# A hybrid encoder layer on one core: attention modulation as columns, x from PSUM straight into fp32r parts, the other modulation rows within the projection

## The chip, the cores and the metric

One core of one Trainium2 chip runs the whole layer in one launch. The metric is the device time of one execution in microseconds (us). TensorE (PE) does matrix products from SBUF into PSUM; VectorE (DVE), ScalarE (ACT) and GpSimd (POOL) do the elementwise work; SyncE (SP), ACT and POOL issue DMAs. The engines run side by side and wait for each other through semaphores that the kernel sets by hand.

## The reference, cut to what matters

```python
# x: 1 x 2048 x 1024, c: 1 x 1024, all float32
mod = silu(c) @ w_ada + b_ada                       # w_ada: 1024 x 6144
sh_a, sc_a, gt_a, sh_f, sc_f, gt_f = split(mod, 6)
h = rms_norm(x, g_pre_attn) * (1.0 + sc_a) + sh_a
dq, dk, dv, fq, fk, fv, f_logit = split(h @ w_in)   # 6 x 512 columns and 8
# rotary on dq, dk; differential attention (4 heads of 2 x 64, v of 128)
log_f = log_sigmoid(f_logit + b_forget); F = cumsum(log_f)
# forgetting attention (8 heads of 64) with F[q] - F[k] added to the scores
mixed = concat(diff_out, fox_out) @ w_out
x = x + gt_a * rms_norm(mixed, g_post_attn)
h = rms_norm(x, g_pre_ffn) * (1.0 + sc_f) + sh_f
x = x + gt_f * rms_norm(moe(h), g_post_ffn)         # 32 experts, top 2
```

The change touches `mod`, the first `h`, and the stretch of `h @ w_in`.

## The kernel before

The layer is a chain of stages, each a block in which every engine has its own list of instructions; a stage begins when all engines have finished the one before. The stages are `modulate`, `split`, `project`, `attend` for "diff" and for "fox", `merge`, `route`, `experts` and `combine`. P = 128, KT = 8 slices of the width 1024, BANK = 512 (one PSUM bank of float32), S = 2048 tokens, CH = 4 chunks of 512 tokens.

`modulate` (line 103). c goes through Silu and is widened to `cwide` (128 equal columns per slice), so that a product gives a modulation row copied over all 128 partitions. w_ada comes in 12 pieces of 512 columns (2 MB each, two buffers, SP's queue), each with its piece of b_ada. For piece n PE makes 8 fp32 products (L248, two passes each), DVE adds the bias and finishes the row (L299 to L311). Pieces 0 to 3 are shift and scale of the attention part: PE turns them by transposes into columns one by one (L258), which DVE copies to `attn_shift` and `attn_gain` (L318, L320). Pieces 4 to 11 are the four rows for later stages, and after each of them PE transposes four chunks of x (`turn_x`, L238). x is loaded by ACT's queue in four groups of 2 MB, the first two after w_ada's first pieces; ACT squares the 16 tiles (L217) and takes the root (L220), DVE multiplies by the reciprocal (L326). From PSUM the transposed chunks go to hT with gain and shift, even ones by ACT (L225), odd ones by DVE (L335). At the end SP stores the four finished rows to DRAM (L196).

`split` (line 341). ACT rounds hT to h_hi (fp32r, L351), DVE subtracts for h_lo (L357). hT stands in SBUF until then.

`project` (line 360). A product in nearly full precision is three fp32r products (`hi_lo_products`, L421: hi x hi, hi x lo, lo x hi; 24 matmuls of 128x512 for one chunk). First the forget weights (8 columns, padded with zeros) are loaded by SP (L458, L459), rounded (ACT L538) and subtracted (DVE L598); PE makes four chunks into the four `acc` banks. For each chunk DVE adds the bias (L610) and, with ACT's Exp and Ln (L543, L545), makes log sigmoid and the running sum (L612 to L621). PE may start unit 0 when the bias of the fourth chunk is added. Then come eight units (diff 0 to 3, fox 0 to 3), the last unit of each kind outside the loop. A unit has 12 steps: n = 0 to 3 make q, 4 to 7 k, 8 to 11 v, a chunk of 512 tokens each. In a diff unit ACT copies q and k to `raw` (L566), PE rotates (L495, one step late), POOL and DVE do the rotary parts (L450, L641, L645), ACT rounds (L578), DVE subtracts (L627). In a fox unit ACT rounds from `acc` (L570) and DVE subtracts (L652). For v, ACT copies, PE transposes one step late (`turn_v`, L506), DVE copies to `full` (L662), SP stores. The weights of the three parts share one buffer `w_raw`: POOL loads the next when DVE has split the last (L406, L593); the loads and splits are spread over steps 0, 4, 8 (load) and 3, 7, 11 (split).

The order of ACT's list at the start of `project` is: forget weights, weights of part 0 and 1, Exp and Ln of all four chunks, then unit 0. DVE's is the same.

## Time and profile before

| | |
|---|---|
| median of 3 runs | 3352.43 us (3344.67 to 3354.24) |
| the profiled execution | 3349.52 us, its span 3347.6 us |
| mean granted clock of TensorE | 0.938 of full speed |
| busy: PE, DVE, ACT, POOL | 87%, 36%, 27%, 6% |
| three products of `project` (L421) | 329.4 + 313.7 + 313.2 us, 800 matmuls each |
| first product of `modulate`, of `project` | at 33.46, at 182.02 us |

Times in the rows are microseconds from the start of the span. PE is a matmul, PEld a weight load, which overlaps matmuls. A row "start us, us" of the timeline merges like instructions; in brackets stands how long the engine had been idle before and who released it. A busy PE is not a PE at its peak: at a granted clock of 0.50 (1.2 GHz) the same matmuls take twice as long as at 1.00 (2.4 GHz).

### The profile page before, as it was taken

The page shows a single profiled execution, that of the slowest core. Times are in us where ns is not written, and L with a number is a line of the kernel's source. Part 1 is how long each engine was busy: PE and PEld are TensorE (multiplying, and loading weights), DVE is VectorE, ACT ScalarE, POOL GpSimd, SP SyncE. Part 2 cuts the span into 40 slices and gives each one's busy share as a digit, 9 for nine tenths or more (in the row PEclk, how much of TensorE's full clock was granted, in tenths as well). Part 3 has the DMA queues.
Part 4 walks back from the last instruction along what each step waited for, and adds up shares of the span by engine and source line. Part 5 has one row for each costly group of instructions (what it writes and reads, how often), then busy time and mean ns, then how long its engine had stood idle before and what let it go on. Part 6 is the DMA issues. An engine that isn't in the chain of part 4 may idle for free. (4 is left out here: it accounts for less than half of the span.)

```text
span 3347.6 us, 43156 instructions
## 1 busy us (share of the span) xinstructions
PE 2919.6 (87%) x13535; PEld 2036.5 (61%) x13537; DVE 1212.5 (36%) x2830; ACT 914.6 (27%) x1637; POOL 209.7 (6%) x299
## 2 busy tenths in 40 slices
PE   5779999996999999999978994898989798899990
PEld 2457778884777789889867873443444344444440
DVE  2433231111897866756644555000000000000007
ACT  2321121111666654444443430000001000011104
POOL 0011110000000000000000000010101010011011
PEclk9989999997999999999989995998999899999995
DMA  8412223325333322322023324556564555644527
GB/s 293 170 64 97 92 88 107 105 100 158 90 100 93 84 71 85 85 76 81 25 72 112 111 84 175 227 202 249 200 236 179 227 227 234 238 161 177 199 83 301
DMA packets 128817, 481.78 MB, mean 144 GB/s; under 512 B 18236, under 2 KB 34652, under 8 KB 115104
## 3 DMA queue, kind: packets, MB, share of 16 engines
q1 hardware_dynamic: 105392, 389.57, 33.1%
q0 software_dynamic: 21168, 81.96, 6.7%
q10 hardware_dynamic: 2112, 8.39, 0.6%
q8 instruction: 82, 1.34, 0.2%
q14 instruction: 63, 0.52, 0.1%
HBM read 388.03 MB, written 91.83 MB: 143 GB/s over the span
## 5 line engine op out<-in xcount | busy, mean ns | idle before, releaser
L421 PE MATMUL prj_acc<-h_hi,prj_w_hi 128*128 128x512 f32 x800 | 329.4, 412 | 40.6 <-DVE prj_w_lo L598 30.3
L1614 PE MATMUL ex_yp<-ex_weights,ex_hidT 128*128 x752 | 358.0, 632 | 1.7 <-DVE ex_hidT L1683 1.7
L1590 PE MATMUL ex_gp<-ex_weights,ex_xT 128*128 x752 | 333.1, 596 | 1.8 <-ACT ex_xT L1648 1.8
L1597 PE MATMUL ex_up<-ex_weights,ex_xT 128*128 x752 | 330.5, 592 | 0.0
L421 PE MATMUL prj_acc<-h_hi,prj_w_lo 128*128 128x512 f32 x800 | 313.7, 392 | 0.0
L421 PE MATMUL prj_acc<-h_lo,prj_w_hi 128*128 128x512 f32 x800 | 313.2, 391 | 0.0
L880 PEld LDWEIGHTS fox_value<-unit_v,fox_probT 128*128 128x128 f32 x2176 | 271.7, 193 | 16.3 <-ACT fox_probT L910 6.1
L880 PE MATMUL fox_value<-unit_v,fox_probT 128*128 128x64 f32 x2176 | 276.8, 271 | 3.0 <-ACT fox_probT L910 2.6
L1614 PEld LDWEIGHTS ex_yp<-ex_weights,ex_hidT 128*128 128x128 f32 x752 | 150.9, 207 | 176.7 <-issue 176.7
L1590 PEld LDWEIGHTS ex_gp<-ex_weights,ex_xT 128*128 128x128 f32 x752 | 143.7, 191 | 182.9 <-issue 182.9
L1597 PEld LDWEIGHTS ex_up<-ex_weights,ex_xT 128*128 128x128 f32 x752 | 139.8, 191 | 157.8 <-issue 157.8
L1688 DVE COPY ex_y<-ex_yp 128x512 f32<-128x512 f32 x47 | 32.5, 692 | 474.3 <-PE ex_yp L1614 474.3
L421 PEld LDWEIGHTS prj_acc<-h_hi,prj_w_hi 128*128 128x128 f32 x800 | 151.4, 189 | 79.7 <-DVE prj_w_lo L598 30.6
L1648 ACT ACTIVATE ex_xT<-ex_ext 128x512 f32<-128x512 f32 x96 | 53.9, 596 | 500.7 <-PE ex_ext L1572 500.7
L900 ACT ACTIVATE fox_prob<-fox_prob,fox_low 128x128 f32<-128x128 f32 (+15 forms) x128 | 153.6, 1200 | 115.1 <-DVE fox_low L945 114.9
L846 PE MATMUL diff_score<-unit_k_both,unit_q_hi 128*128 128x512 f32 (+2 forms) x320 | 146.1, 457 | 38.5 <-DMA unit_v<-v_d 31.1
L900 ACT ACTIVATE diff_prob<-diff_prob,diff_low 128x128 f32<-128x128 f32 (+15 forms) x128 | 153.9, 1202 | 82.8 <-DVE diff_prob L949 81.3
L421 PEld LDWEIGHTS prj_acc<-h_lo,prj_w_hi 128*128 128x128 f32 x800 | 151.5, 189 | 37.7 <-issue 7.7
L421 PEld LDWEIGHTS prj_acc<-h_hi,prj_w_lo 128*128 128x128 f32 x800 | 151.3, 189 | 32.7
L869 PE MATMUL fox_tposed<-consts_sb,fox_prob 128*128 128x128 f32 x1088 | 163.9, 275 | 0.1
L880 PE MATMUL diff_value<-unit_v,diff_probT 128*128 128x128 f32 x1088 | 153.2, 283 | 7.2 <-ACT diff_probT L910 7.2
L945 DVE CUSTOM_DVE_ANT_0 fox_prob<-fox_score,unit_negf,fox_low 128x512 f32<-128x512 f32 (+3 forms) x192 | 124.8, 650 | 88.7 <-PE fox_score L847 51.0
(260 smaller groups left out, 4186.1 us busy)
## 6 DMA issues: line engine op xcount, KB each, us to landing
ex_weights<-in_w_gate SPq DMA_DIRECT2D x32, 2048.0 KB, 12.8
ex_weights<-in_w_up SPq DMA_DIRECT2D x32, 2048.0 KB, 18.2
ex_weights<-in_w_down SPq DMA_DIRECT2D x32, 2048.0 KB, 8.8
mod_w_ada<-in_w_ada SPq DMA_DIRECT2D x12, 2048.0 KB, 7.8
prj_w_raw<-in_w_in POOLq DMA_DIRECT2D x24, 512.0 KB, 4.6
unit_q_hi<-q_hi_d SPq DMA_DIRECT2D x32, 384.0 KB, 4.7
unit_q_lo<-q_lo_d SPq DMA_DIRECT2D x32, 384.0 KB, 5.1
mod_xs<-in_x ACTq DMA_DIRECT2D x4, 2048.0 KB, 11.8
```

Of the source, the lines that this page charges most:

```text
L421: mm = pe.matmul(bank, a_[:, k, :], b_[:, k, rhs_cols], start=(k == 0 and a_ is w_hi[w] and b_ is h_hi), stop=(k == KT - 1 and a_ is w_lo[w]))
L846: pe.matmul(sp_[n % SCORE_BANKS][:, 0:wide], q_hi[b][m][:, rows], k_both[b][m][:, cols], start=True, stop=False)
L869: mm = pe.transpose(tp_[g % TURN_BANKS][:, (k % TPB) * P:(k % TPB + 1) * P], prob[ring(i, m)][:, k * P:(k + 1) * P], t.ident)
L880: mm = pe.matmul(o, probT[n % 3][:, k, :], v[b][:, k * P + cols.start:k * P + cols.stop], start=(k == 0), stop=(k == i))
L900: act.activation(prob[r][:, 0:(i + 1) * P], prob[r][:, 0:(i + 1) * P], ACT.Exp, scale=-1.0, bias=low[:, r, chunks(i) - 1:chunks(i)], accum ...
L945: ins = dve.tensor_tensor_reduce(out=prob[r][:, c * BANK:c * BANK + wd], in0=sp_[n % SCORE_BANKS][:, 0:wd], in1=negf[m][:, c * BANK:c * BA ...
L1590: mm = pe.matmul(gp[:, :], xT[:, k, :], weight(slot, W_GATE, F, k, 0, F), start=(k == 0), stop=(k == KT - 1))
L1597: mm = pe.matmul(up[:, :], xT[:, k, :], weight(slot, W_UP, F, k, 0, F), start=(k == 0), stop=(k == KT - 1))
L1614: mm = pe.matmul(yp[h][:, :], hidT[:, k, :], weight(slot, W_DOWN, D, k, h * BANK, BANK), start=(k == 0), stop=(k == FT - 1))
L1648: act.activation(xT[:, h * TPB:(h + 1) * TPB, :], xtp[h][:, :].rearrange("p (b n) -> p b n", n=P), ACT.Copy).then_inc(s["x_copied"], 1)
L1688: dve.tensor_copy(y[:, BANK:], yp[1][:, :]).then_inc(s["y_copied_v"], 1)
```

## The change

It does three things.

The columns: sh_a and sc_a are made first, directly as columns. w_ada's first 2048 columns come in 8 slices of 128 rows (1 MB each, two buffers), and each slice is the stationary operand of 16 products with one column of `cact`, accumulated in one bank. x is loaded by POOL's queue in four groups over three buffers; squares, root and multiplication go group by group, the fourth between chunks 15 and 16. Constants, biases and small inputs are loaded behind the second slice.

The chunks: `split` and hT are gone. Of each transposed chunk ACT makes `full` (two buffers), h_hi is rounded by DVE (even) or ACT (odd), h_lo is subtracted by DVE. The forget weights are loaded at the end of this stage.

The rows: the other four rows (16 pieces of 256 columns) are made in the steps of the fox units, whose loop is unrolled: DVE multiplies and adds up over the 8 slices, PE adds up over the partitions, DVE copies, SP stores; at the end bias and gain are applied to all four at once. In the forget part all four biases are added first, into four buffers.

```diff
-        w_ada = [p.sb(f"w_ada{i}", [P, KT, BANK]) for i in range(RING)]
-        xs = p.sb("xs", [P, TB, D])
+        w_ada = [p.sb(f"w_ada{i}", [P, 2 * D]) for i in range(RING)]
+        xs = [p.sb(f"xs{i}", [P, TPB, D]) for i in range(GRINGS)]
+        full = [p.sb(f"full{i}", [P, BANK]) for i in range(NF)]
...
@@ modulate, SP
+                for k in range(KT):
+                    if k >= RING:
+                        sp.wait_ge(s_mod, k - RING + 1)
+                    sp.dma_start(w_ada[k % RING][:, :], a["w_ada"][0, k * P:(k + 1) * P, 0:2 * D]).then_inc(s_w[k % RING], 16)
+                    if k == 1:
+                        sp.dma_start(t.consts[:, :], a["consts"]).then_inc(s_small, 16)
...
+                        sp.dma_start(bcol[:, :], a["b_ada"][:, 0:2 * D].rearrange("a (k p) -> p (a k)", p=P),
+                                     allow_slow_non_contiguous=True).then_inc(s_small, 16)
...
@@ modulate, ACT
+                def fill(g):
+                    act.wait_ge(s_xt, g + 1)
+                    if g >= NF:
+                        act.wait_ge(s_lo, g - NF + 1)
+                    k = g % KT
+                    act.activation(full[g % NF][:, :], xtp[g % NX][:, :], ACT.Identity,
+                                   scale=t.attn_gain[:, k:k + 1], bias=t.attn_shift[:, k:k + 1]).then_inc(s_full, 1)
+                    if g % 2:
+                        act.wait_ge(s_full, g + 1)
+                        act.activation(chunk(t.h_hi, g), full[g % NF][:, :], ACT.Copy).then_inc(s_hia, 1)
...
@@ modulate, PE
+                for k in range(KT):
+                    pe.wait_ge(s_w[k % RING], 16 * (k // RING + 1))
+                    for j in range(2 * KT):
+                        mm = pe.matmul(colp[:, j:j + 1], w_ada[k % RING][:, j * P:(j + 1) * P], t.cact[:, k:k + 1],
+                                       start=(k == 0 and j == 0), stop=(k == KT - 1 and j == 2 * KT - 1), skip_group_check=True)
+                    mm.then_inc(s_mod, 1)
...
+                for g in range(NCH):
+                    turn_x(g)
...
@@ modulate, DVE
+                for g in range(NCH):
+                    if g == 2 * KT:
+                        for tg in range(GRINGS, NG):
+                            normalise(tg)
+                    hi_part(g)
+                    if g:
+                        lo_part(g - 1)
...
@@ project
+        def piece_at(kind, u, n, late=0):
+            q, odd = divmod(u * NPROJ + n - late, 2) if kind == "fox" else (0, 0)
+            return q if odd and 0 <= q < NPIECE else None
...
@@ project, POOL
+                        q = piece_at(kind, u, n + 1)
+                        if q is not None:
+                            if q < 2:
+                                pool.wait_ge(s["roped"], UNITS * NQK)
+                            else:
+                                pool.wait_ge(s["piece_summed"], q - 1)
...
@@ project, PE
+                        if n < CH:
+                            pe.wait_ge(s["forget_biased"], n + 1)
                         if n == 0:
-                            pe.wait_ge(s["forget_dve"], 2 + FSTEPS * (CH - 1))
...
+                        q = piece_at(kind, u, n, late=1)
+                        if q is not None:
+                            pe.wait_ge(s["piece_summed"], q + 1)
+                            pe.wait_ge(s["piece_copied"], q)
+                            pe.matmul(modp[:, :], add_up[:, :], part_sum[q % 2], start=True, stop=True).then_inc(s["piece_product"], 1)
...
@@ project, DVE
                 for c in range(CH):
-                    zc, ec = z[c % 2][:, :], ez[c % 2][:, :]
+                    dve.wait_ge(s["forget_product"], c + 1)
+                    dve.tensor_scalar(z[c][:, :], acc[c][0:H, :], t.bforget[:, 0:1], None, ALU.add).then_inc(s["forget_biased"], 1)
+                for c in range(CH):
+                    zc, ec = z[c][:, :], ez[c % 2]
...
+                def sum_piece(q):
+                    dve.wait_ge(s_piece[q % 2], 16 * (q // 2 + 1))
...
+                    for k in range(KT):
+                        if k == 0:
+                            ins = dve.tensor_scalar(part_sum[q % 2], piece[q % 2][:, k, :], t.cact[:, k:k + 1], None, ALU.mult)
+                        else:
+                            ins = dve.scalar_tensor_tensor(out=part_sum[q % 2], in0=piece[q % 2][:, k, :], scalar=t.cact[:, k:k + 1],
+                                                           in1=part_sum[q % 2], op0=ALU.mult, op1=ALU.add)
...
+                        q = piece_at(kind, u, n)
+                        if q is not None:
+                            sum_piece(q)
+                        q = piece_at(kind, u, n, late=2)
+                        if q is not None:
+                            copy_row(q)
...
+                        if final_step(kind, u, n, NPROJ - 2):
+                            finish_rows()
```

## Rows read from the trace of the kernel before

**Rows 1.** Windows: stretch, us, busy PE, PEld, DVE, ACT, POOL (x); PEclk, DMA, GB/s.

```profile
34.00:76.00 42.00, 34.00 (x80) 13.98 (x78) 6.85 (x23) 17.41 (x30) 0.00 (x0) 1.00 0.75 274
76.00:154.00 78.00, 71.54 (x259) 38.85 (x258) 33.14 (x51) 12.49 (x17) 0.00 (x0) 0.98 0.59 209
10.00:28.00 18.00, 0.00 (x0) 0.00 (x0) 1.84 (x9) 0.00 (x0) 0.00 (x0) 1.00 1.01 382
182.00:206.40 24.40, 24.38 (x96) 19.65 (x96) 8.49 (x12) 9.29 (x10) 3.95 (x5) 0.90 0.44 151
2048.00:2068.00 20.00, 17.07 (x61) 14.18 (x62) 14.56 (x63) 0.00 (x0) 0.00 (x0) 0.50 0.00 0
```

**Rows 2.** Timeline of PE (start, us, line): a modulation product, and one after an idle.

```profile
76.38 7.13 PE L248 MATMUL mod_modp<-mod_w_ada,mod_cwide 128*128 128x512 f32 x16
...
98.01 8.83 PE L248 MATMUL mod_modp<-mod_w_ada,mod_cwide 128*128 128x512 f32 x16 [4.13 <-DMA mod_b_ada<-in_b_ada]
```

**Rows 3.** Timeline of PE: the router's products of two tiles.

```profile
2004.15 1.98 PE L1170 MATMUL mrg_rtp<-mrg_w_router_sb,mrg_h2T 128*128 128x36 f32 x16 [2.46 <-ACT mrg_h2T L1215]
...
2012.90 3.63 PE L1170 MATMUL mrg_rtp<-mrg_w_router_sb,mrg_h2T 128*128 128x36 f32 x16 [0.69 <-ACT mrg_h2T L1215]
```

**Rows 4.** DMA issues of the page: queue, count, KB each, median us to landing.

```profile
mod_w_ada<-in_w_ada SPq DMA_DIRECT2D x12, 2048.0 KB, 7.8
...
mod_xs<-in_x ACTq DMA_DIRECT2D x4, 2048.0 KB, 11.8
```

**Rows 5.** Groups of ACT, 27 to 154 us: count, busy us, mean ns, idle before.

```profile
L217 ACT ACTIVATE mod_squares<-mod_xs 128x1024 f32<-128x1024 f32 x16 | 16.9, 1055 | 0.7
L225 ACT ACTIVATE hT<-mod_xtp,attn_shift,attn_gain 128x512 f32<-128x512 f32 x16 | 12.4, 778 | 87.6 <-PE mod_xtp L238 86.9
```

**Rows 6.** Groups of DVE, 43 to 154 us: count, busy us, mean ns.

```profile
L326 DVE TENSOR_SCALAR mod_xs<-mod_xs,mod_rstd 128x1024 f32<-128x1024 f32 x16 | 10.7, 746 | 0.0
...
L303 DVE COPY mod_tmprow<-mod_summed 128x512 f32<-128x512 f32 x2 | 0.9, 428 | 0.1
```

**Rows 7.** Timeline of ACT and DVE: one chunk rounded and subtracted in the projection.

```profile
236.83 0.62 ACT L578 ACTIVATE prj_hi<-prj_full 128x512 fp32r<-128x512 f32 x1
...
238.38 0.69 DVE L627 TENSOR_TENSOR prj_lo<-prj_full,prj_hi 128x512 fp32r<-128x512 f32 x1
```

**Rows 8.** Timeline: the split stage, forget weights, the first product of the projection.

```profile
153.96 14.51 ACT L351 ACTIVATE h_hi<-hT 128x2048 fp32r<-128x2048 f32 x8 [1.91 <-PEq L165]
179.65 1.06 ACT L538 ACTIVATE prj_w_hi<-prj_w_raw 128x1024 fp32r<-128x1024 f32 x1 [11.18 <-DMA prj_w_raw<-in_w_in]
...
182.02 0.79 PE L421 MATMUL prj_acc<-h_hi,prj_w_hi 128*128 128x512 f32 x1 [30.35 <-DVE prj_w_lo L598]
```

**Rows 9.** Timeline: the chain of the first forget chunk, and unit 0's start.

```profile
196.84 0.73 DVE L610 TENSOR_SCALAR prj_z<-prj_acc,bforget 8x512 f32<-8x512 f32 x1
...
200.26 0.63 ACT L545 ACTIVATE prj_ez<-prj_ez 8x512 f32<-8x512 f32 x1
...
201.72 1.21 DVE L621 TENSOR_TENSOR_SCAN prj_z<-prj_scan_ones,prj_ez 8x512 f32<-8x512 f32 x1
...
216.39 0.79 PE L421 MATMUL prj_acc<-h_hi,prj_w_hi 128*128 128x512 f32 x1 [9.98 <-DVE prj_z L610]
...
224.51 0.60 ACT L566 ACTIVATE prj_raw<-prj_acc 128x512 f32<-128x512 f32 x1 [5.05 <-PE prj_acc L421]
...
229.65 1.02 PE L495 MATMUL prj_tposed<-prj_raw,consts_sb 128*128 128x512 f32 x2
```

**Rows 10.** Timeline of DVE in a fox unit; group of a multiply-add of 128x256.

```profile
647.95 0.69 DVE L662 COPY prj_full<-prj_tposed 128x512 f32<-128x512 f32 x1 [5.13 <-PE prj_tposed L506]
...
666.73 0.69 DVE L652 SCALAR_TENSOR_TENSOR prj_lo<-prj_acc,prj_hi 128x512 fp32r<-128x512 f32 x1 [4.67 <-ACT prj_hi L570]
672.25 0.69 DVE L652 SCALAR_TENSOR_TENSOR prj_lo<-prj_acc,prj_hi 128x512 fp32r<-128x512 f32 x1 [4.83 <-ACT prj_hi L570]
...
L964 DVE SCALAR_TENSOR_TENSOR diff_prob<-diff_prob,diff_ratio 128x256 f32<-128x256 f32 x4 | 1.9, 484 | 0.1
```

More of the change, by code:

```diff
@@ L152, in modulate, with chunk @@
         s_dve = p.sem("dve_steps")
-        mod_of = {0: "sh_a", 1: "sc_a", 2: "gt_a", 3: "sh_f", 4: "sc_f", 5: "gt_f"}
-        row = {name: p.sb(name, [P, D]) for name in ROWS}
-        rows = {"sh_a": tmprow, "sc_a": tmprow, "gt_a": row["gate_attn"], "sh_f": row["ffn_shift"],
-                "sc_f": row["ffn_gain"], "gt_f": row["gate_ffn"]}
-        s_rows = p.sem("rows_stored")
-        NSMALL = 12
-        def turned_with(n):
-            each = 4 * KT // (NP - 4)
-            return range((n - 4) * each, (n - 3) * each)
+        NSMALL = 9
+        NG = TB // TPB
+        NCH = NG * KT
+        def chunk(h, g):
+            tg, k = divmod(g, KT)
+            return h[:, k, tg * BANK:(tg + 1) * BANK]
         with nc.Block() as block:
@@ L228, in _ @@
+                for tg in range(GRINGS):
+                    square(tg)
+                act.wait_ge(s_col, 3)
+                for g in range(NCH):
+                    if g == 2 * KT:
+                        for tg in range(GRINGS, NG):
+                            square(tg)
+                    fill(g)
             @block.tensor
@@ L338, in modulate @@
-        p.clear()
-def split(nc, a, t):
-    with ExitStack() as ctx:
-        p = Names(nc, ctx, "spl_")
-        s_hi, s_lo = p.sem("hT_hi"), p.sem("hT_lo")
-        with nc.Block() as block:
-            @block.scalar
-            def _(act):
-                for k in range(KT):
-                    act.activation(t.h_hi[:, k, :], t.hT[:, k, :], ACT.Copy).then_inc(s_hi, 1)
-            @block.vector
-            def _(dve):
-                for k in range(KT):
-                    dve.wait_ge(s_hi, k + 1)
-                    dve.tensor_tensor(t.h_lo[:, k, :], t.hT[:, k, :], t.h_hi[:, k, :].bitcast(F32), ALU.subtract).then_inc(s_lo, 1)
+                for tg in range(GRINGS):
+                    normalise(tg)
@@ L1822, in kernel_program @@
         with ExitStack() as inner:
-            with ExitStack() as first:
-                t.hT = first.enter_context(nc.sbuf_tensor("hT", [P, KT, S], F32, side="right"))
-                modulate(nc, a, t)
-                h = Names(nc, inner)
-                t.h_hi, t.h_lo = (h.sb(n, [P, KT, S], F32R) for n in ("h_hi", "h_lo"))
-                split(nc, a, t)
+            h = Names(nc, inner)
+            t.h_hi, t.h_lo = (h.sb(n, [P, KT, S], F32R) for n in ("h_hi", "h_lo"))
+            t.w_raw = h.sb("w_raw", [P, KT, P])
+            t.s_forget = h.sem("forget_loaded")
+            modulate(nc, a, t)
             project(nc, a, t)
```

349 lines of the change are left out of this document (177 added, 172 removed).

## The prediction

> **What bounds the kernel now.** I read the busy time by stage first, then the timeline of the beginning, then the waits of TensorE. TensorE (PE) is busy 87% of the span, and in the projection its instructions stand almost back to back, so whatever is put on PE there is paid in full. The edits, though, begin where PE is not yet doing the heavy work. In the stretch 34 to 154 us PE is busy nearly all the time, but with twelve products of 128x512 for the modulation rows, of which the attention part needs four [rows 1]. Then PE stands idle for 30.35 us, while ACT and DVE split hT into h_hi and h_lo (14.51 us on ACT, DVE behind it) and the forget weights are loaded and split; the first product of the projection starts at 182.02 [rows 8]. A last hole of 9.98 us lies behind the forget products, where PE waits for the bias add of the fourth chunk [rows 9]. So I need three numbers: when PE starts the forget products in the new order, what becomes of the hole, and what the moved rows cost inside the projection.
>
> **Part 1: the columns.** New: eight slices of w_ada (128 rows x 2048 columns, 1 MB), each with 16 products whose stationary operand is w_ada and whose moving one is a single column. In fp32 each is two weight loads and two matmuls, as it is in the router, where 16 weight loads with 36 moving columns take 1.98 us in one place and 3.63 us in another [rows 3], at the full and at the half clock. Per slice 32 of them: 4.0 or 7.2 us; eight slices 32 or 58 us. With one moving column instead of 36 the end is a little shorter, so I take 7.0 at the half clock (1.2 GHz) and 4.0 at the full one (2.4 GHz). Which of them? The nearest stretch made of weight loads with few moving columns is the routing table: PE is busy 17.07 of 20 us there and the granted clock stays at 0.50 [rows 1]. I take the half clock.
>
> On a rule of the notes: the Trainium skill, page "TensorE: Matmul & The Clock Gate", section "Why this matters for your kernels", says that keeping TensorE busy without a break takes it to the full clock, and its section "LDWEIGHTS (loading the stationary operand)" gives the number of columns divided by 1.2, which is about 107 ns here. By the page this part would be about 27 us of PE work; the trace's routing table speaks against it. The result is rival B, worked out below from rows.
>
> The start is a matter of DMA. A load of 2 MB takes 7.8 us to land alone and 11.8 us when the start is crowded [rows 4]. The first slice is now first in SP's queue and shares the DMA engines with x (6 MB, issued by POOL without waiting for anything, where before ACT's queue held it back). At about 380 GB/s in all [rows 1], half for each queue (my assumption), the first slice lands near 8 us, the second near 13. The small loads (constants, biases, 2048 separate elements of b_ada) now queue behind the second slice and land near 18; the third slice, issued at 15, lands near 23. PE: slices at 8, 15, 23, 30, 37, 44, 51, 58, done at 65. From the third on the loads are hidden by PE. Squares on ACT (12 x 1.2 = 15 us from about 22 us on, the last as the third group of x lands) and normalising on DVE (12 x 0.75) [rows 5, 6] are done by about 44, hidden. Three tiny DVE operations and the first transposes: first chunk ready to be moved at 66.5. Bounds: 50 (full clock, held by 15 MB of DMA at 380 GB/s plus one slice) to 70.
>
> **Part 2: the chunks.** 32 chunks, each: ACT moves PSUM to `full` with scale and shift (0.78 us [rows 5]), DVE (even) or ACT (odd) rounds to h_hi, DVE subtracts for h_lo. ACT per pair: 2 x 0.78 + 0.62 = 2.2 us; DVE per pair: 0.43 + 2 x 0.69 = 1.8 [rows 6, 7]. If these ran freely, 16 x 2.2 = 35 us. But there are only two `full` buffers. The cycle is: fill of an even chunk, its h_hi on DVE (0.43, the next starts after 0.34), the lo of the chunk before (0.69), which frees the buffer for the next fill (0.78), ACT's own h_hi (0.62, overlapped by 0.1), next fill (0.78): 0.34 + 0.69 + 0.78 + 0.52 + 0.78 and four hand-overs of some 0.04 = 3.3 us. 16 pairs: 53 us. Before the third group's chunks (g = 16) both engines turn to the fourth group of x: ACT four squares and a root (5.1 us), then DVE a reciprocal and four multiplications (2.9), only then the h_hi that the loop waits for: +7.2. PE's transposes (1 us per chunk at the half clock at most) are hidden. End at 66.5 + 53 + 7 + 1 for the last lo = 127.7. Bounds for a pair: 2.2 (free) and 3.8 (everything end to end): -17 and +8.
>
> The separate split stage is gone. The forget weights are loaded during the chunks, so from the stage's end only the block change (0.4) and the 2.4 us from ACT's start on them (179.65) to PE's (182.02) remain [rows 8]: PE starts the forget products at 130.5 instead of 182.0. **Gain 51.5 us.** The clock at that start is low in both.
>
> **Part 3: the hole behind the forget products.** The change adds the bias of all four chunks first, so unit 0 may start at once. But ACT and DVE now begin the chain of the first chunk only after the fourth product, and the chain stands in front of everything they do for unit 0. Before, it began with the bias add at 196.84, 14.8 us after PE's start. A link is 0.68 (DVE), Exp, DVE 0.41, a table load and Ln, 0.68, scan 1.2: from 197.61 to 202.93, so 5.4 without the bias [rows 9]. In the old time scale the fourth product ends at 206.4 (216.39 less the idle) and the bias at 207.2; the last Ln ends 207.2 + 3 x 5.4 + 3.3 = 226.7. PE runs products 0 and 1 until 217.3 and then its rotation of chunk 0 waits for ACT's copy until 227.3, 10 us; before, that rotation was at 229.65. The 2.4 us won are given back by the low clock afterwards: product 0, which followed the old hole, took 8.1 us (216.39 to ACT's copy at 224.51) against about 5.4 at the full clock. There is now a low clock in product 2 in its place, after PE has been at the full one. **The hole is moved, not filled: gain 0.** Bounds: 0 and 10.
>
> **Part 4: the rows inside the fox units.** 16 pieces of 256 columns. DVE per piece: one multiplication and seven multiply-adds of 128x256, each waiting for the one before. The nearest row, the same operation on the same shape, is 0.484 us [rows 10], the multiplication by its wider relative 0.35 [rows 6]; 0.35 + 0.04 + 7 x (0.484 + 0.04) = 4.1 us. PE per piece: a product of two passes over 256 columns, 0.45 us, 16 of them, in the path: 7.2. Does the sum hide? In a q or k step DVE is free 0.69 us after the start of its lo (666.73), the next product ends 5.52 - 0.65 us after that start (by the distance to 672.25) [rows 10]: 4.2 us of cover for 4.1, and PE also waits for the copy of the last row behind it (0.35). So 0.3 us each for ten pieces: 3. For the two pieces that begin a unit (q = 6, 12) the load is issued on POOL behind the next weights, whose buffer is freed by DVE only after the sum of the piece before: I estimate 1.7 each, 3.4. In the v steps it doesn't hide at all: in step 9 DVE first waits for the transposes that PE makes in step 10, copies them (start at 647.95, 0.69), and only then sums, while PE, in that same step 10, waits for the sum. That is 0.69 + 4.1 + 0.35 = 5.2 us of standing PE, twice (u = 0, 1), each followed by a low clock; after an idle of 4.13 us the product took 8.83 [rows 2] instead of 7.13, so some 2 us: 14.4. Step 11's sum has the whole next product to hide behind: 0. At the very end two DVE operations of 4x1024 (2 x 1.22) stand before the last v copy and one more store is waited for (0.4): 2.9. Sum: 7.2 + 3 + 3.4 + 14.4 + 2.9 = **30.9 us lost.** Bounds: 13 (no v stall, nothing else) to 45 (each dependent operation at 0.6).
> The fox loop is unrolled, which I cost at nothing: before, no gap shows at its turns beyond the wait for ACT's copy.
>
> **Sum.** 51.5 + 0 - 30.9 = 20.6 us. From the profiled execution's 3349.5 us (span 3347.6 and 1.9 around it): 3329 us. The median of the runs is 2.9 higher; I say 3330. A difference of 0.3% (10 us) is about what a measurement of this kernel can tell from none.
>
> **Rivals.**
> A, as above: 3330. Chance 0.50.
> B, the clock rises during the columns. PE then needs 4.0 us per slice, the ring of two lets a load start only when the slice before the last is done, so about 4.8 per slice, 13 us less in all: 3317. For: PE is busy without a long break. Against: the routing table's 0.50 [rows 1]. Chance 0.20.
> C, the chunks: the two buffers hand over slower than in my chain (3.8 per pair), +8: 3338. Chance 0.12.
> D, the hole is filled, or the two v stalls are less than worked out (the sum is done early): 10 to 13 us less: 3319. Against: the order of the instructions on ACT and DVE. Chance 0.06.
> E, slower than before: DVE's sum is longer than its cover in every step. The price is the excess times 14, and the place is PE's wait for the sum. It takes the remaining gain from a sum of about 4.1 + 20.6 / 14 = 5.6 us on; past an excess of some 4 us the low clock joins (2 us more each), so with 8 us a piece 3330 + 14 x 5.9 = 3413. For: the cover has no reserve. Against: 0.484 is measured with the same operands. Between nothing and this lies a sum of 5 us: 3343. Chance 0.07 for the mild form (within 10 us of before), 0.05 for the full one.
>
> The range: 3309 to 3346 takes in A with its bounds, B, C, D and the mild E. Faster by over 0.3%: 0.46 of A, B's 0.20, 0.10 of C, D's 0.06 = 0.82. Within: the rest of A and C and the mild E, 0.13. Slower: 0.05.
>
> **What the profile would show.** The first product of the projection near 130 us. In the columns PE weight loads 0.22 us apart and a granted clock of 0.50 (A) or 0.11 (B), done by 65. A pair of chunks every 3.3 us. PE idle about 10 us before the rotation of chunk 0, put down to ACT's copy. In the first two fox units an idle of 5 us in step 10 waiting for DVE's sum, and otherwise a few tenths. I am wrong if the chunks run at 2.2 us a pair, if the idle behind the forget products is gone, or if the fox units lengthen by more than 45 us.

## The result, and the profile after

The changed kernel took **3385.19 us** in the median (3383.22 to 3388.59, 4 runs) against 3348.55 for the kernel before (3344.42 to 3354.24, 4 runs): ratio 1.0109 [1.0089, 1.013], slower by 1.1%. The forecast was 3330, and the range ended at 3346. The profiled execution took 3388.59, its span 3386.9 beside 3347.6: 39.3 us more where 20.6 less were expected. By the starts of the same instructions in both traces the difference falls into these stretches:

| stretch | before | after | difference | forecast |
|---|---|---|---|---|
| start to first forget product | 182.0 | 136.6 | -45.4 | -51.5 |
| to the first rounding remainder (lo) of a fox unit | 343.3 | 340.8 | -2.5 | 0 |
| to the last v copy of the projection | 265.2 | 323.8 | +58.6 | +30.9 |
| attention, merge, routing | 1286.3 | 1289.8 | +3.5 | 0 |
| experts, first to last product | 1180.1 | 1204.6 | +24.5 | 0 |
| rest | 90.7 | 91.2 | +0.5 | 0 |

**The columns.** Timeline of PE in the kernel after (start, us, line; idle before and releaser in brackets):

```profile
6.97 13.79 PE L251 MATMUL mod_colp<-cact,mod_w_ada 128*128 128x1 f32 x64 [6.97 <-DMA mod_w_ada<-in_w_ada]
32.13 41.12 PE L251 MATMUL mod_colp<-cact,mod_w_ada 128*128 128x1 f32 x192 [11.38 <-DMA mod_w_ada<-in_w_ada]
```

Two slices take 13.79 us and six 41.12: 6.9 us each, as forecast (7.0). But PE stands for 11.38 us between the second and the third, so that the last product ends at 73 and not at 65. The timeline of SP's queue says why:

```profile
3.63 5.89 SPq L172 DMA_DIRECT2D mod_bcol<-in_b_ada  x1
9.57 15.40 SPq L174 DMA_DIRECT2D subln<-in_g_diff_subln  x1
...
27.16 0.84 SPq L167 DMA_DIRECT2D mod_w_ada<-in_w_ada  x2
```

The third slice was to be issued at 15 us; SP reached it at 27.16, because issuing two of the small loads kept it for 5.89 and 15.40 us. By the Trainium skill, page "Perfetto Trace Analysis", section "DMA Instruction — HWDGE (DVE, Sync)", such a row covers the wait for the descriptor generator, its work and the pushing of the semaphore, not the transfer. The trace agrees: the next issue starts only when the row ends.

How long a weight load lasts, from the view by tile (min/median/max ns): the columns' in the kernel after, then two groups of the router's in the kernel before:

```profile
L251 PEld LDWEIGHTS mod_colp<-cact,mod_w_ada x256: 285/333/338, 6.9 to 72.8; 128*128 128x128 f32 x128
```
```profile
L1170 PEld LDWEIGHTS mrg_rtp<-mrg_w_router_sb,mrg_h2T x16: 186/192/192, 2004.2 to 2005.8; 128*128 128x128 f32 x16
...
L1170 PEld LDWEIGHTS mrg_rtp<-mrg_w_router_sb,mrg_h2T x16: 287/333/333, 2012.9 to 2016.0; 128*128 128x128 f32 x16
```

The granted clock of these two groups reads 1.00 and 0.50. The transposes of x that follow the columns, again from the kernel after, in three stretches:

```profile
L243 PE MATMUL mod_xtp<-consts_sb,mod_xs x14: 421/421/476, 73.7 to 76.5; 128*128 128x128 f32 x14
...
L243 PE MATMUL mod_xtp<-consts_sb,mod_xs x27: 272/273/421, 76.5 to 80.3; 128*128 128x128 f32 x27
...
L243 PE MATMUL mod_xtp<-consts_sb,mod_xs x10: 418/421/474, 86.3 to 89.8; 128*128 128x128 f32 x10
```

And the windows of the kernel after (stretch, us, busy PE, PEld, DVE, ACT, POOL; PEclk, DMA share, GB/s) that bear on the argument:

```profile
50.00:73.00 23.00, 23.00 (x109) 23.00 (x109) 0.00 (x0) 0.00 (x0) 0.00 (x0) 1.00 0.27 92
...
86.20:90.00 3.80, 2.65 (x10) 1.85 (x11) 1.63 (x3) 2.58 (x5) 0.00 (x0) 0.50 0.36 146
...
600.00:680.00 80.00, 65.31 (x268) 52.38 (x267) 31.76 (x64) 9.05 (x13) 5.28 (x6) 0.89 0.40 136
```

The columns' weight loads last 333 ns, as the router's at a granted clock of 0.50 do, and 6.9 us per slice (a load every 0.215 us) is the router's slow case scaled [rows 3]. The row of the granted clock, however, reads 1.00 (2.4 GHz) for this stretch, not the 0.50 that I expected to see. The durations decide against that 1.00. The first transposes behind the columns, up to 76.5, last 421 ns; from then on they last 273, and at 86 to 90 us, where the row does read 0.50, they last 421 again. The row reads 1.00 in the first two of these stretches alike. The kernel before has the same at its start: the products from 33.5 to 37.4 last 999 ns in the median, those from 37.8 to 59.9 last 592, and the row reads 1.00 for both. So TensorE ran at the half clock (1.2 GHz) through the columns and about 3 us beyond, although it was busy without a break from 32.13 on, and the 1.00 of these early windows doesn't show its clock. The price was right, and so was its reason. By the Trainium skill, page "TensorE: Matmul & The Clock Gate", section "LDWEIGHTS (loading the stationary operand)", such a load takes its number of columns divided by 1.2, an estimate of 107 ns; here the trace doesn't agree, neither for the columns (333) nor for the router (192 and 333).

**The chunks.** ACT in the kernel after, timeline, two fills of an even chunk that follow each other:

```profile
78.96 0.78 ACT L213 ACTIVATE mod_full<-mod_xtp,attn_shift,attn_gain 128x512 f32<-128x512 f32 x1 [1.16 <-PE mod_xtp L243]
...
82.22 0.78 ACT L213 ACTIVATE mod_full<-mod_xtp,attn_shift,attn_gain 128x512 f32<-128x512 f32 x1 [1.16 <-DVE h_lo L283]
85.48 0.78 ACT L213 ACTIVATE mod_full<-mod_xtp,attn_shift,attn_gain 128x512 f32<-128x512 f32 x1 [1.15 <-DVE h_lo L283]
```

A pair takes 3.26 us (3.3 forecast), released by DVE's h_lo, the cycle over two buffers that was worked out.

**The first forget product and the hole**, timeline of PE after; they answer to the rows at 182.02 [rows 8] and at 216.39 and 229.65 [rows 9]:

```profile
136.64 0.79 PE L406 MATMUL prj_acc<-h_hi,prj_w_hi 128*128 128x512 f32 x1 [12.74 <-DVE prj_w_lo L623]
...
180.60 2.07 PE L509 MATMUL prj_tposed<-prj_raw,consts_sb 128*128 128x512 f32 x2 [9.49 <-ACT prj_raw L588]
```

The hole has moved from the fourth bias to ACT's copy of chunk 0, with 9.49 us instead of 9.98.

**The fox units.** PE's products for the pieces 2, 4, 6, 8 and 10 (timeline after):

```profile
515.20 0.98 PE L546 MATMUL prj_modp<-prj_rsin,prj_add_up 128*128 128x256 f32 x2 [4.15 <-DVE prj_rsin L672]
...
546.33 1.19 PE L546 MATMUL prj_modp<-prj_rsin,prj_add_up 128*128 128x256 f32 x2 [5.10 <-DVE prj_rsin L672]
...
576.10 0.67 PE L546 MATMUL prj_modp<-prj_rsin,prj_add_up 128*128 128x256 f32 x2 [3.91 <-DVE prj_rsin L672]
...
606.25 1.19 PE L546 MATMUL prj_modp<-prj_rsin,prj_add_up 128*128 128x256 f32 x2 [5.10 <-DVE prj_rsin L672]
...
638.00 1.19 PE L546 MATMUL prj_modp<-prj_rsin,prj_add_up 128*128 128x256 f32 x2 [5.10 <-DVE prj_rsin L672]
```

Those at 546 and 638 are the two v stalls (5.2 forecast). The other three, and two more at 668 and 697, are in q and k steps. The waits view of 470 to 730 us (engine, line, waited for: us in total, times, longest) names the cause:

```profile
PE prj_modp L546 <- DVE prj_rsin L672: 33.6, 13, 5.1
DVE prj_rsin L659 <- DMA prj_cos<-in_w_ada: 19.7, 5, 4.7
```

Five times (pieces 2, 6, 8, 12 and 14) DVE waits for a piece to land, and PE for DVE. The timelines of DVE and of POOL's queue around piece 2:

```profile
499.26 1.20 DVE L615 TENSOR_TENSOR prj_w_lo<-w_raw,prj_w_hi 128x1024 fp32r<-128x1024 f32 x1
...
510.73 0.36 DVE L659 TENSOR_SCALAR prj_rsin<-prj_cos,cact 128x256 f32<-128x256 f32 x1 [3.76 <-DMA prj_cos<-in_w_ada]
```
```profile
501.44 0.88 POOL L391 DMA_DIRECT2D w_raw<-in_w_in  x1 [25.06 <-DVE prj_w_lo L615]
502.31 0.88 POOL L433 DMA_DIRECT2D prj_cos<-in_w_ada  x1
```

POOL stood 25 us at the weight load, which waits for DVE's weight split at 499.26, and the piece's load stood behind it although its buffer was long free. The windows of this stretch, in the kernel before, in the one after and in the looped run below:

```profile
525.30:790.50 265.20, 263.86 (x1189) 217.34 (x1187) 44.50 (x57) 38.40 (x57) 7.95 (x9) 1.00 0.27 95
```
```profile
477.50:801.30 323.80, 287.01 (x1221) 231.92 (x1220) 110.53 (x205) 38.37 (x57) 22.75 (x28) 0.95 0.39 131
```
```profile
478.10:750.70 272.60, 271.19 (x1221) 223.44 (x1219) 109.03 (x203) 38.37 (x57) 22.80 (x28) 1.00 0.45 151
```

Against the kernel before, PE is busy 23.2 us longer and idle 35.4 more. In the looped run PE is busy 7.3 us longer, which is the 16 products (0.46 us each). So 15.8 are matmuls at a lower clock after the seven long stalls (2.3 us each, 2 forecast; in the 13 to 15 us behind each the granted clock reads 0.79 to 0.88), 33.6 the waits, and 1.8 the rest. The finish is enough for that: DVE's last v copy comes 3.0 us after the one before it, where it was 0.9.

**The experts**, whose code is the same. DMA issues of the page (count, KB each, median us to landing), and from the waits view PE's wait for the gathered rows (us, times, longest); first the kernel before, then after:

```profile
ex_weights<-in_w_gate SPq DMA_DIRECT2D x32, 2048.0 KB, 12.8
...
ex_weights<-in_w_down SPq DMA_DIRECT2D x32, 2048.0 KB, 8.8
...
ex_xg<-h_d,ex_ids_now POOLq DMA_INDIRECT x49, 9.4
```
```profile
PE ex_ext L1572 <- DMA ex_xg<-h_d,ex_ids_now: 102.0, 23, 7.9
```
```profile
ex_weights<-in_w_gate SPq DMA_DIRECT2D x32, 2048.0 KB, 13.2
...
ex_weights<-in_w_down SPq DMA_DIRECT2D x32, 2048.0 KB, 9.5
...
ex_xg<-h_d,ex_ids_now POOLq DMA_INDIRECT x49, 11.8
```
```profile
PE ex_ext L1641 <- DMA ex_xg<-h_d,ex_ids_now: 122.7, 29, 8.0
```

All transfers land a little later, and 20.7 us of the 24.5 are PE's waits for the gathered rows. Nothing in these rows says why. The change touches this stage in three indirect ways: tensors lie elsewhere (32 bytes a partition on chip, 16 KB in device memory), other queues were used earlier, and the program is longer, because the fox units are written out.

### The profile page after: what moved, and what is told of

Same layout as the page of the kernel before. It is cut to its first block and busy times, and to the rows that moved or that the text cites. A ratio compares the mean times of both kernels' runs of the same rounds, so it can differ in the third digit from the quotient of the medians.

```text
span 3386.9 us, 43195 instructions
## 1 busy us (share of the span) xinstructions
PE 2924.2 (86%) x13615; PEld 2073.8 (61%) x13617; DVE 1257.4 (37%) x2960; ACT 921.7 (27%) x1664; POOL 230.7 (7%) x324
## 3 DMA queue, kind: packets, MB, share of 16 engines
q0 software_dynamic: 27792, 107.18, 8.8%
## 5 line engine op out<-in xcount | busy, mean ns | idle before, releaser
L406 PE MATMUL prj_acc<-h_hi,prj_w_hi 128*128 128x512 f32 x800 | 336.8, 421 | 12.8 <-DVE prj_w_lo L623 12.7
L1641 PE MATMUL ex_ext<-consts_sb,ex_xg 128*128 128x128 f32 x384 | 68.3, 335 | 122.7 <-DMA ex_xg<-h_d,ex_ids_now 122.7
```

The source lines that it names most:

```text
L406: mm = pe.matmul(bank, a_[:, k, :], b_[:, k, rhs_cols], start=(k == 0 and a_ is w_hi[w] and b_ is h_hi), stop=(k == KT - 1 and a_ is w_lo[w]))
L1641: mm = pe.transpose(xtp[h][:, j * P:(j + 1) * P], xg[:, h * TPB + j::KT], t.ident)
```

## The experiments

The runs of before that went with the sets of experiments had medians of 3355.70, 3355.52, 3353.69 and 3357.52 us. The changed kernel wasn't timed beside them, so the variants of it are compared by stage, and in time with one another.

### Where the tensors lie: three runs

```diff
+        pad32 = p.sb("pad32", [P, KT])                                      # before_sbuf32
+        nc.dram_tensor("pad_d", (len(ROWS), D), F32, kind="Internal").ap()  # before_dram16k
-        t.cact = p.sb("cact", [P, KT])                                      # after_cact_inner
+            t.cact = h.sb("cact", [P, KT])
```

> The kernel before, with one unused tensor of 32 bytes a partition allocated where the change puts the activated conditioning vector; every later on-chip tensor then lies 32 bytes further, as in the changed kernel, and no instruction is another. Theory S (the 24.5 us that the experts' stage grew are due to where the tensors lie on chip): the time rises by 20 to 30 us over the kernel before, to about 3373, and the product's waits for the gathered rows go from 102 us to about 123 us. Rival M (they are due to where the rows lie in device memory, which moved by 16 KB): no change, within 3 us of the kernel before. Rival T (they are due to what the changed kernel did earlier, queues or timing): no change either.

Measured: 3353.32 us, ratio 0.9994 [0.9982, 1.0007], experts' stage 1179.6 us.

> The kernel before, with one unused 16 KB tensor in device memory where the change puts its modulation sums, so that the rows the experts gather and those they store lie 16 KB further, as in the changed kernel; on-chip addresses stay. Theory S (on-chip placement): within 3 us of the kernel before. Rival M (placement in device memory): 20 to 30 us slower, about 3373. Rival T (earlier queues or timing): no change.

Measured: 3357.23 us, ratio 0.9999 [0.9979, 1.0019], experts' stage 1188.0 us in the profiled execution, 8 more, which the times don't show. A stage is read from one execution, so 8 us between two readings tell nothing by themselves.

> The changed kernel with the activated conditioning vector allocated inside the part that ends with the projection, so that all later on-chip tensors lie where they lie in the kernel before; the 16 KB in device memory stay, and so does every instruction. Theory S: 20 to 30 us faster than the changed kernel, about 3361, and the wait for the gathered rows is back at about 102 us. Rivals M and T: no change from 3385.

Measured: 3407.65 us, ratio 1.0144 [1.0118, 1.017], experts' stage 1220.2 us.

Both theories of placement fall for the experts' stage: neither shift alone costs anything that can be measured, and taking the first one out of the changed kernel gives nothing back. But the last run was expected at 3361 or 3385 and is 22 us above the changed kernel. In its profiled execution 15.6 us of that are in the experts' stage and 12.6 in the projection (6.4 ahead of the first lo of a fox unit, 6.2 behind it), where each of the three products has a median of 395 or 396 ns instead of 389 at the same granted clock. The only edit is where `cact` lies, and with it h_hi, h_lo and w_raw, 32 bytes a partition earlier. So a place on chip can cost TensorE time; by which way is not shown.

### The queue and the program's length: four runs

```diff
-            for kind, base in (("diff", 0), ("fox", UNITS)):                # before_unrolled (all engines),
-                with eng.Fori(0, UNITS - 1) as u:                           # before_unrolled_pe (TensorE alone)
-                    body(kind, u, u + base, (kind, u + 1))
+            for u in range(UNITS):
+                body("fox", u, u + UNITS, ("fox", u + 1) if u + 1 < UNITS else None)
-                    act.dma_start(xs[:, 4 * i:4 * i + 4, :],                # before_x_by_gpsimd
+                    pool.dma_start(xs[:, 4 * i:4 * i + 4, :],
-                sp.dma_start(ccol[:, :], ...)                               # after_scalar_queue
+                act.dma_start(ccol[:, :], ...)
```

> The kernel before, with the fox units of the projection written out four times instead of looped, as the changed kernel has them; no instruction's operands or order change. It separates what the longer program does by itself. The experts' stage took 1180 us in the kernel before (1180 and 1188 with shifted tensors) and 1205 to 1220 us in the three versions of the changed kernel. Theory C (the longer program and what it moves in memory slows the later stages): experts' stage 1205 to 1220 us, total about 3380. Theory Q (the kernel before issues the loads of x from ScalarE's queue; the changed one has no such queue, and GpSimd's queue, which also gathers, carries more) and theory P (what GpSimd's queue carried earlier): no change from the kernel before, within 5 us.

Measured: 3394.3 us, ratio 1.0104 [1.0064, 1.0145]; experts' stage 1213.9 us, PE's wait for the rows 128.5. The projection of the fox units took 264.4 us, as before. Theory C holds.

> The kernel before, with the four loads of x issued by GpSimd instead of by ScalarE, so that, as in the changed kernel, no DMA queue of ScalarE's exists. Theory Q (the queue's absence makes the gathers of the experts land later): the head is the same within 2 us, the experts' stage 20 to 40 us longer, total about 3380. Theory C (program length): within 5 us of the kernel before. Theory P (the amount that GpSimd's queue carried before the experts, 21168 packets before and 27792 after): a third of the loss at most, since these loads are 2112 packets.

Measured: 3350.83 us, ratio 0.999 [0.9976, 1.0003]; experts' stage 1177.1 us. No effect: theory Q falls, and P (what GpSimd's queue carried earlier) gets no support from these 2112 packets.

> The changed kernel with the first small load, of the conditioning vector, issued by ScalarE instead of SyncE: one transfer of 4 KB, which brings ScalarE's DMA queue back into the program. Theory Q: the experts' stage falls by 20 to 40 us to about 1180, total about 3360. Theories C and P: no change, within 5 us of the changed kernel.

Measured: 3400.33 us, ratio 1.0122 [1.01, 1.0144]; experts' stage 1220.6 us. No gain: theory Q falls from both sides. The other theories said no change, and the run is 15 us above the changed kernel, nearly all of it in this stage (16.0 more); that is open.

> The kernel before, with the fox units of the projection written out four times in TensorE's program alone (some 560 instructions more there); the other four engines keep their loops. With all five written out, the experts' stage took 1214 us against 1180, with no other change. Theory C1 (what counts is the length of the program as a whole, by where it moves things in device memory): nearly the whole effect, since TensorE's program is by far the longest: experts' stage about 1205 to 1215, total about 3385. Rival C2 (one of the small programs, GpSimd's or SyncE's, which issue the gathers and the weight loads in the experts' stage): experts' stage 1180, total about 3355.

Measured: 3389.16 us, ratio 1.0101 [1.0076, 1.0126]; experts' stage 1218.3 us. TensorE's program alone brings all of it. Its row in the waits:

```profile
PE ex_ext L1580 <- DMA ex_xg<-h_d,ex_ids_now: 129.5, 29, 7.8
```

### Length or place: three runs

```diff
+        nc.dram_tensor("pad_d", (256, D), F32, kind="Internal").ap()        # unrolled_pe_1mb
+                for _ in range(560):                                        # before_tiny560, before_tiny140
+                    pe.matmul(lamp[0:1, 0:1], tiny[:, 0:1], tiny[:, 1:2], start=True, stop=True)
                 pe.wait_ge(s_cwide, KT)
```

> The kernel before with the fox units written out on TensorE, as in an earlier run (experts' stage 1218 us, total 3389), and 1 MB of unused device memory ahead of the rows that the experts gather and store. Theory M (the longer program costs because of where the gathered rows come to lie in device memory against the weights): the stage changes by 10 us or more, most likely back to about 1180. Theory L (the length of the program as such): 1210 to 1225 as without the 1 MB.

Measured: 3391.34 us, ratio 1.009 [1.0069, 1.0111]; experts' stage 1221.0 us. A megabyte moves nothing.

> The kernel before with 560 products of one column put ahead of everything on TensorE, about as many products as the written-out fox units add to its program. They run in the 33 us in which TensorE waits anyway, perhaps 10 to 30 us beyond; only the experts' stage counts. Theory L (length of TensorE's program, whatever stands in it): 1205 to 1220 us against 1180. Rival (the written-out projection itself, its place or its way of running): 1180 within 8.

Measured: 3387.47 us, ratio 1.009 [1.0067, 1.0114]; experts' stage 1207.5 us.

```profile
PE ex_ext L1581 <- DMA ex_xg<-h_d,ex_ids_now: 126.0, 29, 8.3
```

Tiny products before everything else, run once and done by 20.7 us, make a stage 2 ms later 27 us longer. So it is the length of TensorE's program and not the written-out projection.

> The same with 140 products of one column. If the loss grows with the length of the program: about a quarter of it, 1185 to 1190 us in the experts' stage. If it depends on a threshold or on chance in placement: either 1180 or above 1205.

Measured: 3365.98 us, ratio 1.0019 [1.0004, 1.0034]; experts' stage 1190.0 us, 10 more. Beside the kernel before with 16 KB of padding (1188.0) that is little, but the times agree: the ratio's interval lies above 1. Between 140 and 560 products, which differ in nothing else, the stage grows by 17.5 us and the time by 21.5. So the loss grows with the length; how it grows (in proportion, in steps) two points don't tell.

A rival is that the longer program's own loading gets in the way of the transfers. The traces speak against it. Instructions have DMA queues of their own. The larger one moved 82 packets of 16 KB in the whole kernel before, 83 and 86 with 140 and 560 products, 86 with TensorE's units written out, 87 in the changed kernel. During the experts' stage both together moved 3 packets in the kernel before, 3 with TensorE's units written out, 2 with 560 products and 1 in the changed kernel. Not tested is where the weights in device memory, or TensorE's program itself, lie.

### The pieces' loads and TensorE's waits: two runs

In both the load of piece q stands ahead of the weight load in POOL's list; in the second PE's product is one step later, and with it DVE's copy and SP's store:

```diff
+                        if q is not None and q >= 2:
+                            load_piece(q)
                         if n == 0:
                             load_weights(pool, 2, kind, u, U)
-                        q = piece_at(kind, u, n, late=1)
+                        q = piece_at(kind, u, n, late=2)      # only after_first_and_late
```

> The changed kernel with the load of each piece of the modulation weights put ahead of the load of the projection's weights in GpSimd's program (from the third piece on), so that it no longer stands behind a wait for VectorE's weight split. Theory: the waits of VectorE for the pieces 2, 6, 8, 12 and 14 (3.5 to 5.0 us each) and TensorE's idle times of 3.9 to 5.1 us behind them are gone, 4 x 4 us at least, and with the lower clock that follows each (2 us) 20 to 27 us in all; what stays are the 5.1 us at the v steps of pieces 4 and 10 and perhaps the like at 8, 14: total about 3362. Rival: the pieces come late because the transfers themselves are slow among the weight loads and stores; then the idle times stay and the time is within 5 us of 3385.

Measured: 3372.26 us (ratio 1.0045 [1.0028, 1.0063]). DVE's waits for pieces are gone and PE's fell to

```profile
PE prj_modp L551 <- DVE prj_rsin L677: 13.4, 13, 5.1
```

The projection of the fox units took 295.1 us instead of 323.8, 28.7 less where 20 to 27 were expected: 20.2 of it waits, the rest the lower clock behind them. The total missed: about 3362 was expected, and the experts' stage was 1218.3 us instead of 1204.6. POOL's queue shows a piece issued as soon as its buffer is summed, long before the weights:

```profile
489.63 0.88 POOL L428 DMA_DIRECT2D prj_cos<-in_w_ada  x1 [11.85 <-DVE prj_rsin L666]
...
502.45 0.88 POOL L391 DMA_DIRECT2D w_raw<-in_w_in  x1 [11.95 <-DVE prj_w_lo L620]
```

> The changed kernel with the pieces' loads ahead of the weight loads in GpSimd's program, as in the run before, and in addition TensorE's product for a piece and what follows it (VectorE's copy, SyncE's store) one step later. The first step left 13.4 us of TensorE's waits for the pieces' sums (13 times, the longest 5.1 us) and a projection of the fox units of 295 us against 265. Theory: those two 5.1 us waits at the v steps, the lower clock behind them (2 us each) and the 0.3 us of the others are gone, since the sum has a step of 7 us to spare: 17 us, so the fox units take about 278 us, of which 16 products of 0.45 us (7.2), the finish (2.9) and 3 more are what stays. Rival: the 5.1 us are VectorE's own work in the v steps, not TensorE's wait for it, so they come back as waits of TensorE for VectorE's copy or the weight split: no gain.

Measured: 3355.67 us (ratio 0.9996 [0.9985, 1.0007]); 280.0 us for the fox units (278 expected), PE's waits for pieces 6.0 us in 5 times. The rival falls. The experts' stage took 1213.5 us, which, with the 14.8 us that the fox units still cost, cancels the gain ahead of them.

### A loop again, and the head: three runs

```diff
+            i, odd = divmod(n - late, 2)                      # after_looped: four pieces in each unit
+            return i if kind == "fox" and not odd and 0 <= i < 4 else None
...
-                        sp.dma_start(bcol[:, :], ...)         # after_head: all nine small loads
+                        pool.dma_start(bcol[:, :], ...)
...
                     dve.tensor_scalar(z[c][:, :], acc[c][0:H, :], t.bforget[:, 0:1], None, ALU.add)
-                for c in range(CH):                           # after_head: bias and chain in one loop
                     zc, ec = z[c][:, :], ez[c % 2]
```

> The changed kernel with the pieces regular, four in each fox unit (steps 0, 2, 4 and 6: none in the v steps), their loads ahead of the weight loads, product and copy one step later, so that the fox units are a loop again as in the kernel before, and TensorE's program is as short as there. The head stays that of the change. Theory: the experts' stage is back at 1180 us and the attention at 942; the fox units of the projection take 265 + 7.2 (16 products) + 3 to 5 (the finish), about 277; with the first fox product 47 us earlier than before, the span is 3348 - 47 + 12 = 3313, total about 3320 beside 3355. Rival (the loss in the experts' stage is due to something else in the change): experts' stage 1205 to 1220, total about 3350.

Measured: 3316.64 us, ratio 0.9904 [0.9871, 0.9936]. Fox units 272.6 us (277 expected), no wait of PE for a piece at all; experts' stage 1176.7. GpSimd's queue carries the same 27792 packets as in the changed kernel, so theory P falls too:

```profile
PE ex_ext L1638 <- DMA ex_xg<-h_d,ex_ids_now: 101.9, 22, 7.9
```

The attention took 949.2 us from the last copy to its last product, where 942 were expected (before 942.2, after 944.4). Of the 7 us, 2.9 lie ahead of the first score: the finish now stands behind the last v copy, and from that copy to the first score it takes 21.9 us instead of 19.0. The rest is open.

> The changed kernel with two edits ahead of the rope: the ten small loads go to GpSimd's queue behind its third load of x, instead of SyncE's between the second and the third slice of w_ada, and the squares come ahead of the exponential; and the forget gate's bias and chain are one loop again, while TensorE still waits for each bias by itself. Theory: the third slice is issued at 15 us and not at 27, the columns' last product is at 65 us and not at 73, all that follows is 8 us earlier; the hole behind the first rope product (9.5 us) shrinks to 0 to 2 us, as ScalarE's chain ends before the products of the first unit do: 14 to 17 us faster than the changed kernel on this chip (3400), about 3385. Rival 1: the transfer, not the issue, sets the third slice: nothing gained in the columns. Rival 2: the chain keeps VectorE from the bias that TensorE waits for, so that the hole moves ahead of the products: 8 us at most.

Measured: 3394.63 us, ratio 1.0122 [1.009, 1.0154], with the experts' stage at 1224.2. Timeline of SP's queue and of PE:

```profile
1.37 27.87 SPq L167 DMA_DIRECT2D mod_w_ada<-in_w_ada  x5
```
```profile
6.80 13.78 PE L250 MATMUL mod_colp<-cact,mod_w_ada 128*128 128x1 f32 x64 [6.80 <-DMA mod_w_ada<-in_w_ada]
21.89 6.99 PE L250 MATMUL mod_colp<-cact,mod_w_ada 128*128 128x1 f32 x32 [1.31 <-DMA mod_w_ada<-in_w_ada]
30.17 34.29 PE L250 MATMUL mod_colp<-cact,mod_w_ada 128*128 128x1 f32 x160 [1.29 <-DMA mod_w_ada<-in_w_ada]
```

The edit also puts the squares ahead of the exponential on ACT and the normalising ahead of it on DVE. The columns end at 64.5 (65 expected): the issue and not the transfer held the third slice. On POOL's queue the load of bcol took 1.15 us to issue and that of subln 0.56, where SP's took 5.89 and 15.40. The hole behind the rope's first chunk is 3.3 us instead of 9.5, and the first lo of a fox unit comes at 463.3 instead of 477.5: 14.2 us won (14 to 17 expected), none of it given back there. The total is 10 us above the expected 3385, and the experts' stage (1224.2 where the changed kernel and its other unrolled variants had 1205 to 1221) holds part of that.

> Both of the two runs before: four regular pieces in each fox unit in a loop, and the two edits of the head. Theory: the gains add up, since they lie in stages that follow one another: 3320 - 15 = 3305 us, 1.5 per cent below the kernel before. Rival: what the head gains is given back in the fox units or the experts' stage, and it is no faster than the one with the loop alone.

Measured: **3305.6 us** (3303.72 to 3311.12), ratio 0.9859 [0.9837, 0.9881] to the kernel before, 1.4% faster than it and faster than any other version tried. Window of its fox units:

```profile
463.00:736.00 273.00, 271.66 (x1224) 223.87 (x1222) 108.98 (x202) 38.88 (x58) 22.76 (x28) 1.00 0.46 151
```

PE is busy 271.66 of 273 us at a granted clock of 1.00. In the 272.6 us from the first lo to the last v copy it is busy 271.2, 7.4 more than the 263.9 of before, which is 16 products at 0.46. The experts' stage took 1180.8 us. So the seven kernels with a short program for TensorE (before, four variants of it, the one with 140 products among them, and the two looped ones) have 1176.7 to 1190.0 in this stage, and the ten with a longer one 1204.6 to 1224.2. What makes up the 20 us within the longer ones is not shown.

## Why the prediction was wrong

**The sum was 60 us off, and two steps hold 52 of it.**

*Part 1, the columns: missed by 8 us in one term.* 6.9 us per slice was right (7.0), so rival B didn't come about, and the durations confirm the half clock behind it, though the row of the granted clock reads 1.00 there. The step that failed is "the third slice, issued at 15": I counted the small loads by when they land and not by how long SP needs to issue them. They were issued ahead of the third slice for 24.7 us in all (from 2.46 to 27.16). Away from SP, the end is at 64.5.

*Part 2, the chunks: right.* 3.26 us per pair for 3.3. Rival C fell. From the first fill (74.90) to PE's first forget product (136.64) it took 61.7 us; forecast were 64 from 66.5. So 45.4 us were won where I said 51.5, and the eight that are missing are the columns', less two.

*Part 3, the hole is moved: right,* 9.49 us in its new place, 2.5 us gained to the first fox lo. The run with bias and chain in one loop shows that it could be filled (3.3).

*Part 4, the fox units: 58.6 us and not 30.9.* The products (0.46 for 0.45 us), the few tenths (0.3) and the two v stalls (5.10 and 2.3 of clock, for 5.2 and 2) hold; DVE's sum is 0.34 + 3.61 us (4.1 forecast), so rival E didn't come about: the kernel is slower, as E had it, but for other reasons. **The step that failed is "for the two pieces that begin a unit (q = 6, 12) ... I estimate 1.7 each".** POOL's weight load stands ahead of a piece's load at step 0, at step 4 and at step 8. At step 8 (pieces 4 and 10) the sum starts late enough in the v step to hide it, and piece 0 doesn't wait either; the other five (2, 6, 8, 12, 14) do. Each costs 3.9 to 5.1 us of idle PE, not 1.7, and each is followed by the low clock. Five at (4.3 + 2.3) are 33 us where 3.4 were counted; 28.7 came back when the load alone was put first. The prediction had named the mechanism, but had counted it for two pieces of sixteen, at less than half its size and without the low clock behind it.

*"The fox loop is unrolled, which I cost at nothing": the second step that failed,* and one that no row of before could have priced. It costs nothing in the fox units themselves (264.4 for 265.2 us), but 24.5 us in the experts' stage of the changed kernel, and 34, 38 and 41 in the three runs that unroll the kernel before. The looped version of the change has the old stage (1176.7). What is shown: TensorE's program alone does it, tiny products at its start do it, more of them do more, and neither the tested shifts of tensors (32 bytes on chip, 16 KB and 1 MB in device memory) nor ScalarE's queue matters to this stage. What is seen in the stage is that gathers and weights land later. By which way a longer program slows transfers is not shown, and I leave it open.

## What to carry to other kernels

When a load is added to a queue, list for every one of them what it stands behind and what that waits for; a free buffer is worth nothing behind a blocked instruction. Put loads of many single elements where no large load queues behind their issue, and keep a regular pattern, so that a loop can stay a loop. After a change, compare also the stages that it does not touch.

## What was unexpected of the hardware

- The length of TensorE's program slows a later, unchanged stage, in which TensorE waits 102 of 1180 us for gathered rows: 140 products of one column more, 10 us; 560 more, 27 us; the fox units written out, 34 to 41 us. The two shifts of tensors in the kernel before cost nothing that the times show.
- With h_hi, h_lo and w_raw 32 bytes a partition earlier in the changed kernel, the products of the projection had medians of 395 to 396 ns instead of 389, 12.6 us in all.
- Issuing a load of single elements kept SP for 5.89 us, and the one behind it for 15.40; on POOL's queue the same two took 1.15 and 0.56 us.
- A stream of fp32 weight loads with one moving column stayed at the half clock (333 ns a load, one every 0.215 us) although TensorE was busy without a break from 32.13 to 73.25 us. The granted clock of the windows reads 1.00 there; the transposes right behind it (421 ns, then 273) show what it was.
